# Earlier conditioning tiles, small rows on another queue, and S5 columns one group at a time in a two-layer trunk

### What is the reference?

```python
mod = (silu(c) @ ada_w[layer] + ada_b[layer])        # six vectors of 1024
h = rmsnorm(x, norm_g) * (1 + sc_m) + sh_m
u = h @ mix_w_in                                     # 1024 -> 512 pool | 512 S5
# pooling: causal means over 2, 4, 8, 16 tokens, minus the token, then a 128x128 product each
pooled = (cs - lag) / minimum(t, win) - u_pool
# S5: 32 groups of 16 channels, 64 complex states each
step = exp(log_step); mag = exp(lr * step)
ar, ai = mag * cos(li * step), mag * sin(li * step)
fr = ((ar - 1) * lr + ai * li) / (lr*lr + li*li)
fi = (ai * lr - (ar - 1) * li) / (lr*lr + li*li)
bbr, bbi = fr * b_re - fi * b_im, fr * b_im + fi * b_re
x_t = (ar + i ai) * x_{t-1} + (bbr + i bbi) @ u_t    # over 256 tokens
y = Re(C x) + d * u; y = gelu(y); y = y * sigmoid(y @ w_glu)
```

### What was edited?

The rows other than c go from SyncE's queue to ScalarE's, ahead of log_step, x and b. C and the pool weights are loaded after the S5 half of `mix_w_in` instead of after the pool half. On TensorE the S5 columns come one group at a time with the scan's inputs between them; the B turns move ahead of the conditioning's last turn. On VectorE the norm of x moves behind the S5 parameters, and table quarters 2 and 3 move into the scan, ahead of blocks 2 and 4. GpSimd scales its pooling bands in another way, and the filler products (`stay_warm`) have other counts.

```diff
-WARM_ROWS, WARM_C, WARM_NORM, WARM_ADA, WARM_GATHER, WARM_ROUTE = 36, 10, 16, (11, 6), 8, 2
+WARM_ROWS, WARM_C, WARM_NORM, WARM_GATHER, WARM_ROUTE = 20, 8, 8, 8, 2
 # SyncE
-            small(rows[120:128, 1, :], by_p(a["c"][0]))
-            small(rows[0:96, 0, :], a["ada_b"]...)          # and eight more
+            sp.dma_start(rows[120:128, 1, :], by_p(a["c"][0])).then_inc(s["small_gate_in"], 16)
-                if (kind, n) == ("mixin", 0):
+                if (kind, n) == ("mixin", 1):               # loads of c_raw and pw
 # ScalarE
+            load(rows[96:112, 0, :], a["s5_lam_re"]..., "small_gate_in")   # and eight more
+            load(log_step, a["s5_log_step"].broadcast_to([P, 2 * NQ]), "step_dec_in")
             load(x[:, :, :], a["x"][0].rearrange("(b p) d -> p b d", p=P), "x_dec_in")
-            load(log_step, a["s5_log_step"].broadcast_to([P, 2 * NQ]), "step_dec_in")
             for i, n in enumerate(("s5_b_re", "s5_b_im")):
                 load(b_raw[:, i], a[n][0].rearrange("(q g) n h -> (g n) q h", g=2), "s5_in")
-            table_sines(0)
+            table_sine(0, 0)
+            table_sine(0, 1)
+            u_copy(0)
+            u_copy(1)
 ...                                                         # ct copies
+            u_copy(2)
+            u_copy(3)
+            table_sine(1, 0)
+            table_sine(1, 1)
+                if q in (2, 3):
+                    table_sine(2, q - 2)
+                if q in (4, 5):
+                    table_sine(3, q - 4)
 # GpSimd
-                c.then(g.tensor_tensor(b, b, inv_cnt[:, i:i + 1].broadcast_to([P, NB, TOK]), ALU.mult), "band_ready")
+                head = b[:, 0, 0:16]
+                c.then(g.tensor_scalar(head, head, float(win), None, ALU.mult), "band_ready")
+                c.then(g.tensor_tensor(head, head, inv_cnt[:, i], ALU.mult), "band_ready")
 # VectorE
-            norm_x(1)                                       # ahead of the S5 parameters
+            norm_x(1)                                       # behind them
             dve.wait_ge(s["s5_in"], 32)
 ...
             table_turns(1)
-            table_turns(2)
-            table_turns(3)
             for q in range(NQ):
+                if q in (2, 4):
+                    table_turns(1 + q // 2)
 # TensorE
-            for i in range(3):
+            for i in range(2):
                 ada_mm(i)
                 ada_turn(i)
-                if i == 0:
-                    pe.wait_ge(s["cols_ready"], 1)
-                    turn_x(1)
-                if i:
-                    stay_warm(WARM_ADA[i - 1], 5)
+            stay_warm(WARM_NORM, 5)
+            pe.wait_ge(s["cols_ready"], 1)
+            turn_x(1)
+            ada_mm(2)
+            ada_turn(2)
             ada_mm(3)
+            b_turn(0)
+            b_turn(1)
             ada_turn(3)
 ...
+            u_columns(0)
+            u_columns(1)
             s5_in(0)
+            turn_c()
+            u_columns(2)
+            u_columns(3)
+            s5_in(1)
             for p in range(NQ // 2):
                 beside(2 * p)                               # beside(0), beside(1): pool columns
-                if p + 1 < NQ // 2:
+                if 1 <= p < NQ // 2 - 1:
                     s5_in(p + 1)
```

More of the change, by code:

```diff
@@ L220, in hybrid_trunk @@
         t_row = s5_tmp[:, :]
-        inv_cnt = area(11264, 4, TOK)
+        inv_cnt = area(11264, 4, 16)
         xn0 = area(0, NB, D)
@@ L305, in hybrid_trunk @@
             ada_copied ada_turned ada_summed mod_ready inv_ready band_ready
-            step_exp step_ready mag_ready inv_tail turn_ready turn_sin tab_ready tab_sin bx_zero bx_ready b_turned bt_ready c_turned ct_zero ct_ready
+            step_exp step_ready mag_ready turn_ready turn_sin tab_ready tab_sin bx_zero bx_ready b_turned bt_ready c_turned ct_zero ct_ready
             xn_ready turned hT_low hT_high gs_ready u_mm u_ready pool_mm pool_in_ready pool_out_mm pool_out
@@ L436, in by_p @@
                 return v.rearrange("(r p) -> r p", p=P)
-            def small(dst, src):
-                sp.dma_start(dst, src).then_inc(s["small_gate_in"], 16)
-            small(rows[120:128, 1, :], by_p(a["c"][0]))
[L441 to L449, removed]
+            sp.dma_start(rows[120:128, 1, :], by_p(a["c"][0])).then_inc(s["small_gate_in"], 16)
             wg = a["moe_w_gate"][0].rearrange("e (k p) n -> e p k n", p=P)
@@ L565, in _ @@
                          allow_small_or_imprecise_dtypes=True), "consts")
-            for i, win in enumerate(POOL_WINDOWS):
-                c.inc(g.memset(inv_cnt[:, i, 16:TOK], 1.0 / win), "inv_tail")
+            c.inc(g.memset(bx, 0.0), "bx_zero")
             c.inc(g.memset(ct, 0.0), "ct_zero")
-            c.inc(g.memset(bx, 0.0), "bx_zero")
             for i, win in enumerate(POOL_WINDOWS):
                 b = band[:, i]
-                c.then(g.memset(b, 1.0), "consts")
+                c.then(g.memset(b, 1.0 / win), "consts")
                 c.then(g.affine_select(out=b, in_=b, compare_op=ALU.is_ge, fill=0.0, base=0,
@@ L578, in _ @@
                 pool.wait_ge(s["inv_ready"], 1)
-                pool.wait_ge(s["inv_tail"], 4)
-                c.then(g.tensor_tensor(b, b, inv_cnt[:, i:i + 1].broadcast_to([P, NB, TOK]), ALU.mult), "band_ready")
+                head = b[:, 0, 0:16]
+                c.then(g.tensor_scalar(head, head, float(win), None, ALU.mult), "band_ready")
+                c.then(g.tensor_tensor(head, head, inv_cnt[:, i], ALU.mult), "band_ready")
             for b in range(NB):
@@ L583, in _ @@
                 c.then(g.tensor_tensor(v, v, ident[:, :].unsqueeze(1).broadcast_to([P, 4, P]), ALU.subtract), "band_ready")
-            pool.wait_ge(s["tab_sin"], 2)
             for q in range(NQ):
-                if q == NQ // 2:
-                    pool.wait_ge(s["tab_sin"], 4)
+                if q % 4 == 0:
+                    pool.wait_ge(s["tab_sin"], q // 2 + 2)
                 pool.wait_ge(s["z_ready"], 2 * (q + 1))
@@ L636, in load, with by_p @@
                 act.dma_start(dst, src).then_inc(s[name], 16)
+            def by_p(v):
+                return v.rearrange("(r p) -> r p", p=P)
+            load(rows[96:112, 0, :], a["s5_lam_re"][0].rearrange("(r g) n -> r (g n)", g=2), "small_gate_in")
+            load(rows[112:128, 0, :], a["s5_lam_im"][0].rearrange("(r g) n -> r (g n)", g=2), "small_gate_in")
+            load(rows[0:96, 0, :], a["ada_b"].rearrange("l (r p) -> (l r) p", p=P), "small_gate_in")
+            load(rows[0:64, 1, :], a["norm_g"].rearrange("l i (r p) -> (l i r) p", p=P), "small_gate_in")
+            load(rows[64:68, 1, :], by_p(a["pool_scale"][0]), "small_gate_in")
+            load(rows[68:72, 1, :], by_p(a["s5_d"][0]), "small_gate_in")
+            load(rows[72:88, 1, :], by_p(a["m2_norm_g"][0]), "small_gate_in")
+            load(rows[88:120, 1, :], by_p(a["m2_conv_b"][0]), "small_gate_in")
+            load(rows[:, 2, :], a["m2_conv_w"][0].rearrange("k (r p) -> (k r) p", p=P), "small_gate_in")
+            load(log_step, a["s5_log_step"].broadcast_to([P, 2 * NQ]), "step_dec_in")
             load(x[:, :, :], a["x"][0].rearrange("(b p) d -> p b d", p=P), "x_dec_in")
-            load(log_step, a["s5_log_step"].broadcast_to([P, 2 * NQ]), "step_dec_in")
             for i, n in enumerate(("s5_b_re", "s5_b_im")):
@@ L696, in _ @@
             act.wait_ge(s["cT_zero"], 3)
-            act.wait_ge(s["x_dec_in"], 16)
-            squares(0)
             act.wait_ge(s["cols_ready"], 1)
@@ L706, in _ @@
             c.inc(f(prm[:, MAG], prm[:, LRSTEP], ACT.Exp), "mag_ready")
-            ada(0)
             act.wait_ge(s["turn_ready"], 1)
@@ L710, in _ @@
                 c.inc(f(prm[:, row], prm[:, row], ACT.Sin, scale=TWO_PI), "turn_sin")
+            ada(0)
+            act.wait_ge(s["x_dec_in"], 16)
+            squares(0)
             def bt_copy(i):
                 act.wait_ge(s["b_turned"], i + 1)
-                c.inc(f(bt[:, 2 * i:2 * i + 2], bank(6 + i, 2, 2, P), ACT.Copy), "bt_ready")
+                c.inc(f(bt[:, 2 * i:2 * i + 2], bank(4 + i, 2, 2, P), ACT.Copy), "bt_ready")
             ada(1)
@@ L717, in _, with table_sine, u_copy @@
             ada(3)
-            hT_high(1, 1, mod[:, 0, 0])
             for i in range(2):
                 bt_copy(i)
[L722 to L729, removed]
-            table_sines(0)
[L731 to L734, removed]
+            hT_high(1, 1, mod[:, 0, 0])
+            def table_sine(quarter, k):
+                act.wait_ge(s["tab_ready"], quarter + 1)
+                part = tables[:, k, quarter * NQ // 4:(quarter + 1) * NQ // 4]
+                if k:
+                    c.inc(f(part, part, ACT.Sin, bias=quarter_turn[:, 0:1], scale=-TWO_PI), "tab_sin")
+                else:
+                    c.inc(f(part, part, ACT.Sin, scale=TWO_PI), "tab_sin")
+            def u_copy(m):
+                act.wait_ge(s["u_mm"], m + 1)
```

(92 more changed lines are left out.)

### What did one profiled run look like?

How to read it: one execution, slowest core, us unless ns; L and a number is a source line. 1 busy time by engine, 2 the same in 40 slices (tenths; PEclk the granted TensorE clock), 3 DMA queues, 4 the chain that set the end, 5 groups by cost and what they waited for, 6 DMA issues and landing times.

```text
span 1561.2 us, 23330 instructions
## 1 busy us (share of the span) xinstructions
PE 1505.0 (96%) x10049; PEld 860.3 (55%) x10050; DVE 410.4 (26%) x902; ACT 212.1 (14%) x412; POOL 82.7 (5%) x105
## 2 busy tenths in 40 slices
PE   8999999999999999999997899999999999999996
PEld 6545687777588855554342443443466734567432
DVE  5793442222255556232010100010100010100202
ACT  3431200000331154220000000000000010000001
POOL 5161000000000012000000000000000000000000
PEclk8999999999999999999999999999999999999999
DMA  9678667765645435657999999979999999999995
GB/s 335 210 252 306 242 220 265 269 216 189 229 163 208 150 101 202 245 231 305 406 413 407 409 412 408 409 276 406 411 410 407 408 412 408 410 411 401 410 400 218
DMA packets 160937, 491.38 MB, mean 315 GB/s; under 512 B 16368, under 2 KB 19376, under 8 KB 148528
## 3 DMA queue, kind: packets, MB, share of 16 engines
q1 hardware_dynamic: 153024, 482.52, 80.2%
q10 hardware_dynamic: 7792, 7.14, 1.6%
HBM read 488.54 MB, written 1.09 MB: 314 GB/s over the span
## 4 chain that ended last, share of the span: by engine, by line
PE 88%; DMA 6%; DVE 3%; issue 2%; SPq 1%; ACT 1%; POOL 0%; DVEq 0%
PE bank L1963 27%; PE bank L1452 23%; PE bank L2002 14%; PE bank L1685 5%; DMA ring<-in_moe_w_down 5%; PE bank L1794 4%; PE bank L1859 3%; PE bank L1926 2%; PE bank L1955 2%; PE bank L1477 1%; PE bank L1983 1%; SPq L474 1%; DMA ring<-in_ada_w 1%; PE bank L1809 1%; PE bank L1466 1%
## 5 line engine op out<-in xcount | busy, mean ns | idle before, releaser
L1963 PE MATMUL bank<-ring,arena 128*32 128x256 f32 (+2 forms) x2872 | 330.6, 449 | 7.5 <-DMA ring<-in_moe_w_gate 4.2
L1452 PE MATMUL bank<-arena,ring 128*128 128x256 f32 x1264 | 279.4, 380 | 1.3 <-ACT arena L757 1.0
L1452 PEld LDWEIGHTS bank<-arena,ring 128*128 128x128 f32 x1264 | 237.4, 190 | 33.5 <-ACT arena L757 1.5
L1963 PEld LDWEIGHTS bank<-ring,arena 128*32 128x32 f32 (+1 forms) x2872 | 141.7, 121 | 184.2 <-issue 133.4
L2002 PE MATMUL bank<-ring,arena 128*32 128x256 f32 (+1 forms) x1456 | 182.3, 467 | 6.5 <-DMA ring<-in_moe_w_down 6.5
L1373 DVE TENSOR_TENSOR arena<-arena,bank 128x512 f32<-128x512 f32 (+2 forms) x42 | 24.2, 596 | 610.1 <-PE bank L1963 561.2
L1963 PE MATMUL bank<-arena 128*32 128x256 f32 (+2 forms) x1224 | 150.2, 451 | 4.0 <-DMA arena<-in_moe_w_up 2.0
L2002 PEld LDWEIGHTS bank<-ring,arena 128*32 128x32 f32 (+1 forms) x1456 | 69.1, 121 | 109.2 <-issue 74.8
L1963 PEld LDWEIGHTS bank<-arena 128*64 128x64 f32 (+1 forms) x1224 | 63.2, 123 | 82.5 <-issue 56.1
L906 ACT ACTIVATE arena<-bank 128x512 f32<-128x512 f32 (+2 forms) x42 | 21.0, 525 | 590.7 <-PE bank L1983 534.7
L1685 PE MATMUL bank<-ring,arena 128*128 128x512 f32 x176 | 76.7, 594 | 1.6 <-PE bank L1452 1.6
(11 more groups left out here) (309 smaller groups left out, 1142.5 us busy)
## 6 DMA issues: line engine op xcount, KB each, us to landing
ring<-in_moe_w_gate SPq DMA_DIRECT2D x85, 1024.0 KB, 20.2
ring<-in_moe_w_down SPq DMA_DIRECT2D x79, 1024.0 KB, 18.4
ring<-in_moe_w_up SPq DMA_DIRECT2D x73, 1024.0 KB, 18.6
ring<-in_ada_w SPq DMA_DIRECT2D x24, 2048.0 KB, 8.9
arena<-in_moe_w_up SPq DMA_DIRECT2D x39, 1024.0 KB, 18.4
arena<-in_moe_w_down SPq DMA_DIRECT2D x33, 1024.0 KB, 17.8
arena<-in_moe_w_gate SPq DMA_DIRECT2D x27, 1024.0 KB, 19.9
ring<-in_m_w_in SPq DMA_DIRECT2D x12, 2048.0 KB, 8.1
```

The source lines that it names most:

```text
L1452: ins = mm(out_, l, r, start=i == 0, stop=i == len(pairs) - 1, **kw)
L1963: ins = mm(ps[base + b // per][m * h:m * h + m, w * (b % per):w * (b % per) + w], hcur3[:, kc, m * b:m * b + m], sl[:, kc - half * rows, w ...
```

### How long did it take before?

| what | value |
|---|---|
| measured time, median of 3 (lowest to highest) | 1558.07 us (1556.01 to 1558.17) |
| span of the profiled execution | 1561.2 us |
| TensorE busy, over the span | 1505.0 us (96%) |
| VectorE busy, over the span | 410.4 us (26%) |
| ScalarE busy, over the span | 212.1 us (14%) |
| GpSimd busy, over the span | 82.7 us (5%) |
| bytes moved by DMA, mean rate | 491.38 MB, 315 GB/s |
| TensorE busy in 20 to 30 us, granted clock | 7.33 us, 0.64 |
| TensorE busy in 30 to 40 us, granted clock | 9.17 us, 0.84 |
| VectorE busy in 80 to 90 us | 9.62 us |
| DMA share in 20 to 30 us | 1.07 |

### Faster or slower?

The kernel now needs 1.1% more time.

The changed kernel takes 1577.14 us (median of four runs, 1570.14 to 1577.47) against 1558.12 us (median of four, 1556.01 to 1560.43): the ratio over the runs is 1.0106, with a 95% interval of 1.0087 to 1.0125, and the two medians lie 19.0 us apart. So it is slower by some 14 to 19 us. The span of its profiled execution is 1575.7 us, 14.5 us more than before. A span is some 1.8 us shorter than the time of its run (1575.7 against 1577.47 us here), so the profiled run before, with its 1561.2 us, was slower than that kernel's median: the two traces can account for 14.5 us and not for the 19.0 us of the medians.

The account below looks back on a forecast made before the run. In the first 80 us TensorE was taken to bound the chain mostly, VectorE close behind; later hT +7.6, shorter TensorE stretch -3, stall and clock +1 gave about +5 us: 1563 us, range 1548 to 1571, slower at 0.50.

Parts of the forecast that it names:

- the three terms: First 80 us: +7.6 us until hT, -3 us on TensorE's stretch, +1 us for its stall and clock; about +5 us.
- The main cause: ScalarE's queue: b behind nine rows and x, beside the tiles, lands at 38 against 24.9 us; hT 7.6 us later.
- The failed step: TensorE, first S5 column to third pair's input: its own work stays, the 36.5 us shrink by some 3, not 8.6.
- The term that was too small: TensorE in the first 80 us: it stalls on b_turn and its clock may sink again; 1 us added.
- The other side: Both halves of b by 25 us: conditioning some 5 us earlier, VectorE's 5.31 us wait gone, end about 1549.5 us.
- The shift passes through whole: End of the first stage: it releases the later ring slots, so the stage's shift should reach the kernel's end whole.

### Why was the prediction right in its direction and wrong in its size?

The prediction was slower, by about 5 us (1563, range 1548 to 1571). It came out slower by some 14 to 19 us, outside the range. In the profiled runs the three terms came out as +6.8 us up to the modulated input hT (forecast +7.6), +3.9 us from hT to the start of block 4, the first block of the scan's third pair (forecast -3), and +3.2 us from there to the scan's end (forecast +1, for TensorE's stall on the turns of b and its clock): 14.0 us in place of 5.6.

- **The main cause: the loads of b, put behind nine rows and x and beside the weight tiles.** With the loads of b alone moved ahead of the tiles the changed kernel took 1561.25 us instead of 1577.14; with the nine rows put back on SyncE's queue it took 1561.82 us. This mechanism was predicted, and its term came out near by some luck, as its parts were off against each other. x was taken to be in at 12 us and landed at 16.9 us; up to 16 us were allowed for each half of b, and they took 12.3 and 11.0 us, so that b_im, estimated at 38 us, landed at 40.1 us. The VectorE work from there to hT was taken as 11.5 us and took 8.5 us. (Nine rows left the way of the conditioning tiles, not ten.) In the trace the loads of ScalarE's queue land in their order (x at 16.9, b_re at 29.2, b_im at 40.1 us), and b_im, with SyncE's tiles beside it, needed 33.2 us from its issue; issued ahead of the tiles it needed 4.7 us. The Trainium skill says in "DMA: Bandwidth & Descriptors", section "Queues, rings and completion order", that each DMA engine takes turns between the queues that have work for it, packet by packet; by that rule the many small packets of b wait in turn for the large ones of the tiles, and the trace agrees: b_im landed 11.0 us after b_re beside the tiles, and 1.6 us after it ahead of them.
- **What the prediction did not see in it:** the issue of b_im held ScalarE itself for 12.28 us, so that the conditioning began 6.3 us later than before (20.86 against 14.52 us), not earlier. This did not set hT, as b came later still: from the landing of b_im on VectorE worked up to hT without a wait, and with b_im issued only after ScalarE's SiLU of c the first conditioning product began at 14.10 us, and hT at 48.63 instead of 48.93 us. By an estimate from the changed kernel's rows the conditioning alone would have let hT begin at about 43.3 us: ScalarE's last copy for it ended at 41.86 us, TensorE's column sums take 1.05 us, VectorE's two short steps 0.4 us. The late b also cost TensorE's clock: its first S5 column took 6.18 us, against 5.38 us before and 3.72 us with the rows back, where block 4 began 39.0 instead of 41.3 us after hT.
- **The failed step: that the stretch from the first S5 column to the third pair's input is TensorE's own work, shrinks by some 3 us, and takes the moved tables for nothing.** TensorE's stretch measured 35.2 us against 35.4 us: besides the slower first column the second pooling projection gained a wait of 0.78 us, and ScalarE's copies of C had cost TensorE 1.14 us of idle time before, not 2. Above all VectorE set the start of block 4. The scan now starts after two of the four S5 column groups, while the pooling columns still come behind all four, and ScalarE's first negation for the scan stands behind its copy of the first pooling columns. That copy now began 17.45 us after the first pair's input, against 9.41 us before. So GpSimd's products waited for the negation, and VectorE's third scan waited 4.89 us for the products. Behind that stall the table quarter of 6.37 us (4.3 us where GpSimd was idle) came on top, and from hT to block 4 it took 3.9 us more than before instead of 3 us less. With ScalarE's first two negations put ahead of its copies of the pooling columns block 4 began 5.1 us earlier, and with the two moved table quarters put back ahead of the scan 5.0 us earlier.
- **The term that was too small: 1 us for TensorE's clock.** The slower first column accounts for 0.8 us of it, inside the stretch above. After TensorE's idle 3.09 us ahead of the fourth pair the granted clock averaged 0.78 in 90 to 100 us and 0.71 in 100 to 110 us, between its two levels (1.2 and 2.4 GHz), and the rest of the scan took 47.9 instead of 44.7 us. With the negations first the clock stayed at 1.00 and the rest took 44.3 us. Together with the stall this is worth about 9 us by the medians: 1568.03 us with the negations first and 1568.42 us with the tables ahead, against 1577.14 us. One of the four runs of the changed kernel took 1570.14 us, so the size of this gain is less sure than its sign.
- **The other side, as told:** if b landed by 25 us, hT was to come some 5 us earlier and the kernel to end at 1549.5 us. With the rows back b was in by 24.3 us and hT came 4.8 us earlier, but the kernel took 1561.82 us, because the failed step above and the clock behind it ate the gain: the last product came at 124.25 us, against 124.11 us before.
- **The shift passes through whole, as told:** what follows the last product took 1437.6 us against 1437.1 us.

With the rows back and the negations first the kernel took 1558.55 us, the ratio to before being 0.9990 (0.9975 to 1.0004). So the two causes account for the whole loss, but not by a sum: alone the two repairs took 15.3 and 9.1 us off, together 18.6 us. What the order by column groups is worth once both are mended, if anything, is not settled.

### What carries over to other kernels?

Before small, finely cut loads are put behind others on a queue, ask which engine needs them and what will run beside them: 128 KB landed in 3.6 to 4.7 us ahead of the weight tiles and in 33.2 us behind other loads and beside the tiles. When producers are reordered on one engine, read the in-order lists of all engines that serve the same loop: here a copy for the pooling branch, untouched in ScalarE's list, became a stall of 4.89 us in the scan. Work that is moved into a loop is free only as far as the engine really waits there, and its waits must be counted anew after the move.

### What did the runs show of the hardware that was not expected?

- A DMA issue is not always short. The issue of b_im (2,048 runs of 64 bytes by its access pattern) took 4.19 us before and 12.28 us in the changed kernel, and ScalarE, whose queue it was, executed nothing meanwhile; on SyncE's queue, ahead of the tiles, it took 1.44 us. The Trainium skill's "DMA: Bandwidth & Descriptors", section "Issuing engines are not separate DMA queues", says that issuing from several engines saves only the sequencer's issue time, usually small beside the DMA; here that time was over a third of the 33.2 us from issue to landing.
- VectorE's instructions stretch while GpSimd works. Of the six products of b before, three took 1.37 to 1.38 us while GpSimd worked, and the last two, after GpSimd had ended at 29.4 us, 0.42 and 0.43 us; in the changed kernel, with GpSimd idle, all six took 0.42 to 0.43 us. In the table quarter inside the scan, with GpSimd multiplying, the four scalings took 2.25 instead of 1.14 us and the subtraction 2.18 instead of 1.23 us. The Trainium skill's "GPSIMD Engine Reference", section "8. Key points", says that the two engines share SBUF interfaces and contend for them when a VectorE instruction has two SBUF inputs or runs in a two-port mode; the trace agrees for the products and the subtraction, which read two tiles, and for the scalings, which read one, it does not show the mode.
- After a pause of 3.09 us on TensorE the granted clock averaged 0.78 and 0.71 in the two windows of 10 us from 90 us on, and 16 products that take 1.92 us at full clock still took 3.23 us at 103.18 us. A pause of that length does not always cost as much: with b_im issued after ScalarE's SiLU of c TensorE idled 3.10 us there, and the same products took 1.92 us again at 100.34 us. A pause of 0.78 us ahead of the second pooling projection left its products as fast as those of the first (7.11 against 7.13 us).
